# A weight stream that waits for the tile two places ahead before it issues the next

### Which function is being tuned?

```python
xn = rmsnorm(x, norm_g[l])
memn = rmsnorm(mem, mem_norm_g[l])
(s_u, s_z, c_h, c_b, c_c, c_z, a_q, a_k, a_v, a_z, m_q, m_z) = jnp.split(xn @ w_in[l], split_at, axis=-1)
y_ssm = ssm_branch(s_u, lam_re[l], ..., d_skip[l], w_glu[l]) * jax.nn.silu(s_z)
y_conv = conv_branch(c_h, c_b, c_c, conv_w[l]) * jax.nn.silu(c_z)
y_att = swa_branch(a_q, a_k, a_v, attn_q_g[l], attn_k_g[l], sinks[l], rel_bias) * jax.nn.silu(a_z)
y_mem = mem_branch(m_q, memn, w_mem_kv[l], mem_q_g[l], mem_k_g[l]) * jax.nn.silu(m_z)
merged = jnp.zeros_like(x)
for bi, yb in enumerate((y_ssm, y_conv, y_att, y_mem)):
    gate = jax.nn.sigmoid(xn @ w_merge[l, bi] + b_merge[l, bi])
    merged = merged + gate * (yb @ w_branch[l, bi])
x = x + merged @ w_out[l]
```

### Which lines change?

A helper gives the semaphore and the count that stand for "tile t has landed". In `load`, from tile 2 on, SyncE waits for tile t - 2 before it issues tile t. The wait on TensorE and the ring of eight slots stay as they are.

```diff
+ON_ORDER = 2
...
+        def landed(t):
+            return s_raw[t % RAW], (t // RAW + 1) * 16
+
...
             def load(t):
                 if t >= RAW:
                     sp.wait_ge(s_mm, UNITS * (t - RAW + 1))
+                if t >= ON_ORDER:
+                    sp.wait_ge(*landed(t - ON_ORDER))
                 src = stream[t, :, 0:UNITS * UC] if t < shared else w_out[t - shared]
                 sp.dma_start(raw[:, t % RAW, :], src).then_inc(s_raw[t % RAW], 16)
```

### Where does the old version spend its time?

How to read it: one execution, slowest core, us unless ns; L and a number is a source line. 1 busy time by engine, 2 the same in 40 slices (tenths; PEclk the granted TensorE clock), 3 DMA queues, 4 the chain that set the end, 5 groups by cost and what they waited for, 6 DMA issues and landing times.

```text
span 699.0 us, 6860 instructions; the slowest of 8 cores (696.3 to 699.0 us)
## 1 busy us (share of the span) xinstructions
PE 595.1 (85%) x2950; PEld 223.4 (32%) x2950; DVE 120.7 (17%) x193; ACT 77.1 (11%) x137; POOL 149.4 (21%) x203
## 2 busy tenths in 40 slices
PE   1876999998999999999999999779977997666575
PEld 0222333332333344433455553223332322111121
DVE  3010322000031100000000003104949202000100
ACT  1030200000200252000113211200000100000000
POOL 5205000000195010032011101973844300000000
PEclk9998999999999999999999999999999999999999
DMA  8999999999999999999999999999999999999994
GB/s 252 331 342 330 333 330 339 332 335 330 343 337 331 338 338 337 337 312 338 339 338 332 338 336 339 336 336 332 333 337 340 335 337 337 335 331 345 335 332 164
DMA packets 32238, 229.82 MB, mean 329 GB/s; under 512 B 4016, under 2 KB 4160, under 8 KB 4688
## 3 DMA queue, kind: packets, MB, share of 16 engines
q1 hardware_dynamic: 31104, 226.86, 96.3%
q0 software_dynamic: 208, 1.60, 0.7%
q10 hardware_dynamic: 896, 0.93, 0.7%
HBM read 229.10 MB, written 0.27 MB: 328 GB/s over the span
## 4 chain that ended last, share of the span: by engine, by line
PE 47%; DMA 46%; DVE 3%; POOL 2%; issue 1%; SPq 0%; ACT 0%; POOLq 0%
DMA raw<-in_stream 43%; PE acc L566 18%; PE acc L600 14%; DMA raw<-in_w_out 3%; PE acc L579 3%; DVE own_w L1257 2%; PE side L709 2%; PE side L672 2%; PE acc L589 2%; PE acc L583 1%; PE side L700 1%; PE acc L573 1%; PE acc L786 1%; POOL own_z L1480 0%; POOL own_t L1481 0%
## 5 line engine op out<-in xcount | busy, mean ns | idle before, releaser
L566 PE MATMUL acc<-raw,xs_prm 128*64 128x512 f32 x960 | 231.2, 614 | 36.4 <-DMA raw<-in_stream 31.4
L566 PEld LDWEIGHTS acc<-raw,xs_prm 128*64 128x64 f32 x960 | 62.1, 139 | 178.5 <-issue 117.7
L600 PE MATMUL acc<-raw,m_cols 128*128 128x512 f32 x128 | 62.7, 635 | 12.2 <-DMA raw<-in_stream 12.0
L600 PE MATMUL acc<-raw,x_own 128*128 128x512 f32 x96 | 48.3, 599 | 0.0
L600 PEld LDWEIGHTS acc<-raw,m_cols 128*128 128x128 f32 x128 | 24.4, 201 | 50.0 <-issue 42.2
L600 PE MATMUL acc<-raw,x_lo 128*128 128x512 f32 x64 | 34.1, 615 | 2.0 <-DMA raw<-in_stream 2.0
L429 POOL TENSOR_SCALAR stat<-stat 128x2 f32<-128x2 f32 (+2 forms) x5 | 1.0, 196 | 154.3 <-DVE stat L1171 108.0
L579 PE MATMUL acc<-raw,xs_prm 128*64 128x512 f32 x128 | 32.5, 610 | 0.7 <-DMA raw<-in_stream 0.7
L1378 POOL TENSOR_TENSOR tab<-decay,cosines 128x512 f32<-128x512 f32 x4 | 5.1, 1267 | 104.9 <-PE side L700 54.9
L1257 DVE TENSOR_TENSOR_SCAN own_w<-ssm_par,own_z 128x64 f32<-128x64 f32 x64 | 26.9, 496 | 2.1 <-POOL own_z L1461 2.1
L600 PEld LDWEIGHTS acc<-raw,x_own 128*128 128x128 f32 x96 | 17.6, 190 | 22.0 <-issue 21.9
(11 more groups left out here) (285 smaller groups left out, 516.0 us busy)
## 6 DMA issues: line engine op xcount, KB each, us to landing
raw<-in_stream SPq DMA_DIRECT2D x204, 1024.0 KB, 21.0
raw<-in_w_out SPq DMA_DIRECT2D x8, 1024.0 KB, 22.9
mem_rows<-in_mem SPq DMA_DIRECT2D x1, 2048.0 KB, 19.6
x_rest<-in_x_rest_t SPq DMA_DIRECT2D x1, 1536.0 KB, 27.1
bc<-in_ssm_bc POOLq DMA_DIRECT2D x1, 1536.0 KB, 14.8
xs_prm<-in_x_own_t SPq DMA_DIRECT2D x1, 600.0 KB, 6.6
bias<-line_dram ACTq DMA_DIRECT2D x2, 256.0 KB, 8.9
x_res<-in_x_own ACTq DMA_DIRECT2D x1, 256.0 KB, 9.3
```

The costliest lines, as they stand in the source:

```text
L566: last = pe.matmul(acc[half[h], g.banks[0], :], y[:, i, :], w[h], start=first, stop=final and not g.gate)
L600: last = pe.matmul(acc[:, b, :], a, w[k], start=kt == 0, stop=kt == g.kts - 1)
```

### What were the times without the change?

| | us |
|---|---|
| median of 3 runs | 701.49 |
| lowest to highest | 701.26 to 703.16 |
| the profiled execution's own time | 700.83 |
| its span on the slowest core (core 5) | 699.0 |
| TensorE busy | 595.1 |
| VectorE, ScalarE, GpSimd busy | 120.7, 77.1, 149.4 |

### What was expected?

The prediction took the stream of weight tiles to bound the kernel. It added gaps of 0.01 us for each of 210 tiles to 701.5 us and forecast 703 us, range 694 to 723 us.

### What happened to the run time?

The edit cost 11.0% of the run time.

The kernel takes 779.21 us after the change, beside 702.24 us before it on the same chip: 1.110 times the time, 95% interval 1.107 to 1.113, so 77 us more. The execution that the profile shows took 790.57 us, with a span of 788.8 us on its slowest core; part of the chip was slower in it (cores 4 and 5 took 785 to 789 us, cores 2, 3, 6 and 7 took 756 to 762 us), so its size is a little too large while its form is the same on every core.

A forecast was written before the change was run, and what follows sets the result against it.

The forecast's parts named there:

- The stream bounds the kernel, TensorE is the follower: 17.50 to 681.00 us: weight tiles stream at 334 to 337 GB/s, DMA share 0.99 or 1.00; TensorE mostly has slack.
- Landing time is mostly standing in line, and the line would shorten: Weight tiles: of 21.0 us to landing, 3.13 us is transfer, the rest queueing behind six to seven tiles, shortened to two.
- The long times of other loaded transfers would shrink with the line: ScalarE's queue: 256 KB needed 8.9 us under load; much of that should shrink as the line of tiles shortens.
- The turn-around of 1.5 us: Between tile t - 2 landing and the new tile's transfer being acknowledged: 0.33 + 1.2 = 1.5 us, fitting into 3.13 us.
- 1.6 us left for the spread: While tile t - 1 feeds the engines for 3.13 us, 1.6 us remains for the spread between a tile's sixteen parts.
- The gap of 0.01 us per tile: In the tile stream: the spread opens a small gap now and then, about 0.01 us per tile over 210 tiles.
- the margin against which it stood: Per tile in the stream: the 1.6 us left of 3.13 us after the estimated turn-around of 1.5 us.
- the dear case that was named: In the tile stream: if loaded latency did not shrink, gaps of 0.15 us per tile would give 733 us.
- the parts of the kernel that were said to stay: Kernel ends and stream: about 14 us filling the queue, 212 tiles and 6 MB at the same rate, 18 us tail.
- The other side, a rate 1% higher with fewer reads open: Over 664 us of streaming: cores disturb each other less, rate rises 1%, giving 695 us; any faster outcome had chance 0.29.

### Why was the prediction wrong?

**Main cause.** With the wait on the tile two places back, each new tile is issued with only one tile left in the queues, and that is too little. That tile lasts 3.1 us at the rate before. The new one needs a turn-around (from the landing that SyncE waits for until the new tile's data move and its landing is signalled) that took 2.65 us where it was measured alone, with one tile open at a time, and its issue waits for the slowest of the sixteen parts in which a tile lands, 1.4 us after the fastest. So once per tile some engines run out of queued work or begin their next packets late: 3.2 us from landing to landing became 3.5 to 3.6 us, over 210 tiles the measured 77 us (779.2 against 702.2 us), or 0.37 us per tile. Shown by: with the wait on the tile three places back the kernel took 702.9 us beside 705.9 us before it on the same chip (the quickest executions 689.4 and 692.2 us), so the number of tiles in the queues decides and not the wait as such; with the wait on the tile just before it took 1110.7 us; and after the change the packets begun 1.6 to 2.4 us after an issue took 0.49 us where those begun at once took 0.37 us and all of those before took 0.39 us, while the engines with a packet under way fell from 15.8 to 14 of 16 in just that window.

**The stream bounds the kernel, TensorE is the follower: right.** DMA share 0.99 to 1.00 and 334 to 337 GB/s before; the time followed the rate (293 to 308 GB/s after) and TensorE's idle time ahead of tiles only grew along.

**Landing time is mostly standing in line, and the line would shorten: right.** 21.0 us from issue to landing fell to 7.1 us.

**The long times of other loaded transfers would shrink with the line: not borne out for the one that was named.** A transfer of 256 KB on ScalarE's queue, taken as the sign that loaded transfers are slow, needed 8.9 us before and 9.3 us after. Its slowness was set aside on this ground.

**The turn-around of 1.5 us: the step that failed.** It is the time between the landing that SyncE waits for and the moment when the next tile feeds the engines, and it was taken from the output's 256 KB: 2.0 us from issue to landing less 0.8 us of transfer, plus 0.33 us for the issue. The output is one small write on an idle queue; a 1 MB load on sixteen engines isn't like it. With one tile open at a time a tile took 5.12 us from landing to landing, 2.65 us over its packets (eight for each engine, of 0.309 us). In that run engines begin 0.97 to 1.70 us after the issue, one after another, their first packets take about 0.4 us longer than the later ones, and 0.34 us pass from the last packet to the landing. The Trainium skill has a fixed cost of about 2.0 us for a DMA issued from GpSimd, most of it the receipt after the last byte (page "DMA: Bandwidth & Descriptors", section "Anatomy of one DMA — SWDGE (gpsimd) path"); for these loads from SyncE the trace gives 2.65 us, with the larger part ahead of the first data, and the measurement decides.

**"1.6 us left for the spread" between a tile's sixteen parts: failed with it.** The spread was 1.4 us, which would just have fitted into 1.6 us. With the turn-around of 2.65 us only 0.5 us was left, so by that sum the fastest engines lacked about 1 us (2.65 + 1.4 - 3.1). The part in the middle of a tile lands 0.9 us before the last one, so a middling engine lacked 2.65 + 0.9 - 3.13 = 0.4 us, near the 0.37 us measured. That agreement is an estimate by hindsight, and it is weak: 2.65 us holds for the engine that begins last, 1.70 us after the issue. One that begins in the middle of 0.97 to 1.70 us needs 0.37 us less, and the sum then gives it a loss of 0.05 us. The order of size is explained, the 0.37 us is not derived. The same sum gives no loss when each tile is issued as two units of 512 KB, each waiting for the unit four places back, which leaves 1.5 MB at the issue. Yet those lost 41 us over units without the wait (765.0 against 724.3 us), so the sum doesn't carry over to other sizes.

**The gap of 0.01 us per tile, 703 us, and a range that ended at 723 us.** The term measured 0.37 us, 37 times as much. It was the only number in the sum that had no row behind it, and the margin against which it stood was the difference of two numbers of like size. Even the dear case that was named, 0.15 us per tile and 733 us, was too small, and the range ended below it. Two slips in the sums changed nothing: 701.5 + 210 x 0.01 is 703.6, and the parts of the kernel that were said to stay (14 us, then 212 tiles and 6 MB at 335 GB/s, then 18 us) add up to 714 us and not to 701.5 us, since the stream already moves 251 GB/s in the first 17.5 us and 168 GB/s in the last 18 us.

**The other side, a rate 1% higher with fewer reads open.** The direction wasn't absurd: with a single tile open the packets took 643 us of each engine in all, where they had taken 673 us. But the engines then stood still 42% of the time. What the memory gives back in packet time is much less than what the gaps take.

**Still open.** Four things:

- How the 77 us divide between engines that have nothing and packets that are late. On the slowest core of the profiled execution the time without a packet of the stream grew by 32 us and the packets by 58 us; on core 3, which took 760 us, it was 33 us and 31 us. With one tile open the first packets after a gap took about 0.4 us more than the later ones. 58 us over 212 tiles is 0.27 us per tile, which one such late packet per engine and tile would cover; that is an estimate.
- How long the turn-around is while a tile in front still flows. After the change the first part of that tile lands 2.0 us after the issue. Engines that began on the new tile 0.97 to 1.70 us after the issue would hardly have waited, yet the fewest engines are at work 2.0 to 2.2 us after it. So they may begin later than that; it wasn't measured.
- Why packets of 512 KB units got longer with 1.5 MB left while the engines were hardly ever idle.
- Why the cores part. Before the change all eight took 696 to 699 us; after it they took 748 to 776 us in one execution and 754 to 778 us in another, mostly alike in pairs (0 and 1, 2 and 3, and so on). So the 77 us are the loss of the slowest pair, and the quickest core lost some 50 us. In the profiled execution the time without a packet of the stream was alike on all eight cores (50 to 60 us, 22 to 27 us before), and what differs is how long the packets took (704 to 731 us, 671 to 675 us before).

### What carries over to other kernels?

A stream that bounds a kernel needs enough queued at each issue to cover the turn-around of a loaded transfer, the wait for the slowest of its parts, and some more for the reads that should already be open: here 1 MB left (3.1 us) cost 11%, 2 MB left (6.3 us) cost nothing measurable. Take the turn-around from a transfer of the same kind, size and direction, never from a small one that happens to run alone; where no such row exists, the range has to allow for a factor of two in it. And a high busy share doesn't say that a stream runs at its rate: with units of 512 KB and 1.5 MB left the share was 96.8%, beside 96.3% for units without the wait, and the packets took 740 us instead of 694 us. Look at bytes per second as well.

### What did the runs show of the hardware that was not expected?

- Loads into 64 partitions at a time ran at 229 GB/s with the engines always busy, against 329 GB/s over the span for loads into 128; the median 8 KB packet took 0.56 to 0.59 us instead of 0.309 us. The Trainium skill says that partitions 0 to 63 reach only 8 of the 16 DMA ports of the buffer (page "SBUF — State Buffer", section "Door 1: The DMA port swizzle"). The same page of the Trainium skill has two transfers at once, one on each half, gain only 6% over a single one (section "Can I just issue two DMAs to hit both halves?"); the runs agree, as consecutive blocks lay on opposite halves here, up to four of them open, and the rate stayed low.
- Loads of 4 KB per partition instead of 8 KB, with the same bytes and no wait for a landing, cost 3.2% (724.3 against 702.6 us). The most common packet took 0.159 us, where half of the 0.309 us of an 8 KB packet is 0.155 us, and the mean was 0.199 us, where half of 0.388 us is 0.194 us.
- A tile's sixteen parts drift apart when nothing holds them. The median time from the first to the last of them was 6.5 us on core 5 before the change (4.9 to 6.9 us on the eight cores), 2.5 us with the wait on tile t - 3, 1.4 us with t - 2 and 0.5 to 0.7 us with t - 1.
